# Pair levels of the second mixer: only the later half of each pair of blocks as queries on TensorE, and half as many columns kept by VectorE

## The diff under test

For levels 1 to 7 the moving operand of each matmul is a view that takes only the later block of each pair: 64 columns instead of 128, in runs of l columns. The result is packed, 64 columns per chunk, into the first half of bank 2. The predicated copy takes mask, PSUM and PAIRS through matching views, 256 columns instead of 512. The stationary operand, the number of matmuls and all waits are as before, and level 0 is unchanged.

```diff
--- before.py
+++ after.py
@@ -1842,6 +1842,10 @@
 
             return i or 2
 
+        def later(x, o):
+
+            return x.rearrange("p (m two l) -> p m two l", two=2, l=1 << (o - 1))[:, :, 1]
+
         def scores_of(i, n):
             return PS[:, FOX_BANK[i], FOX_COL[i]:FOX_COL[i] + n]
 
@@ -1861,7 +1865,11 @@
                         pe.wait_ge(*kept(h - 1, 7))
                 for c in range(TT):
                     cols = slice(c * P, (c + 1) * P)
-                    m = pe.matmul(PS[:, 2, cols], left[:, cols], right[:, cols], start=True, stop=True)
+                    if o:
+                        out, x = PS[:, 2, c * P // 2:(c + 1) * P // 2], later(right[:, cols], o)
+                    else:
+                        out, x = PS[:, 2, cols], right[:, cols]
+                    m = pe.matmul(out, left[:, cols], x, start=True, stop=True)
                 m.then_inc(*pair_mm.up(h, o))
 
             def level(h, o):
@@ -2167,8 +2175,17 @@
                     dve.wait_ge(*kept(h, o - 1))
                 elif h:
                     dve.wait_ge(*o_mm(h - 1))
-                dve.copy_predicated(PAIRS[:, :, :], LEVELS[:, o:o + 1].bitcast(U32).to_broadcast([P, TT, P]),
-                                    PS[:, 2].rearrange("p (c t) -> p c t", t=P)).then_inc(*kept.up(h, o))
+                if o == 0:
+                    dve.copy_predicated(PAIRS[:, :, :], LEVELS[:, 0:1].bitcast(U32).to_broadcast([P, TT, P]),
+                                        PS[:, 2].rearrange("p (c t) -> p c t", t=P)).then_inc(*kept.up(h, o))
+                    return
+                l = 1 << (o - 1)
+                m = P // (2 * l)
+                mask = LEVELS[:, o:o + 1].bitcast(U32).rearrange("p c (m two l) -> p c m two l", two=2, l=l)[:, :, :, 1]
+                dve.copy_predicated(PAIRS[:, :, :].rearrange("p c (m two l) -> p c m two l", two=2, l=l)[:, :, :, 1],
+                                    mask.to_broadcast([P, TT, m, l]),
+                                    PS[:, 2, 0:S // 2].rearrange("p (c m l) -> p c m l", c=TT, l=l)) \
+                    .then_inc(*kept.up(h, o))
 
             def level(h, o):
                 if o < 7:
```

## The program it belongs to

```python
def step(state, xs):                      # one chunk of tokens
    qt, kt, it, bt = xs                   # bt: cumulative log decay
    diff = bt[:, :, :, None, :] - bt[:, :, None, :, :]
    decay = jnp.exp(jnp.where(mask, diff, -jnp.inf))
    a = jnp.einsum('bhtd,bhsd,bhtsd->bhts', qt, kt, decay)
    o_intra = jnp.einsum('bhts,bhsv->bhtv', a, it)
    o_inter = jnp.einsum('bhtd,bhdv->bhtv', qt * jnp.exp(bt), state)
    ...
```

## The kernel as it stood

| | before |
|---|---|
| device time, median of 3 | 3066.3 us (3065.56 to 3073.03) |
| profiled execution | 3070.84 us, its span 3069.4 us |
| PE busy | 2944.0 us (96%) |
| PEld busy | 2381.5 us (78%) |
| DVE busy | 1127.0 us (37%) |
| ACT busy | 1064.5 us (35%) |
| POOL busy | 1237.9 us (40%) |

### Its profile

How to read it: one execution, slowest core, us unless ns; L and a number is a source line. 1 busy time by engine, 2 the same in 40 slices (tenths; PEclk the granted TensorE clock), 3 DMA queues, 4 the chain that set the end, 5 groups by cost and what they waited for, 6 DMA issues and landing times.

```text
span 3069.4 us, 33375 instructions
## 1 busy us (share of the span) xinstructions
PE 2944.0 (96%) x13720; PEld 2381.5 (78%) x13720; DVE 1127.0 (37%) x2052; ACT 1064.5 (35%) x1429; POOL 1237.9 (40%) x932
## 2 busy tenths in 40 slices
PE   7999998999999999999999989999989999899998
PEld 6888876766887888877888778888868877778886
DVE  7344026964224311014220166666641141232201
ACT  3222134344344322223222345445432253432221
POOL 2454433232225344443444423434424435444442
PEclk9999999899999999999999999999999999999999
DMA  6454222111112122221222212212212322222221
GB/s 254 190 210 187 95 83 78 56 55 63 55 55 96 69 96 96 96 96 69 96 96 96 96 66 80 72 69 83 69 55 96 110 81 98 83 79 99 97 96 69
DMA packets 41848, 290.77 MB, mean 95 GB/s; under 512 B 4576, under 2 KB 6880, under 8 KB 9568
## 3 DMA queue, kind: packets, MB, share of 16 engines
q1 hardware_dynamic: 36320, 257.17, 23.4%
q10 hardware_dynamic: 5376, 31.46, 2.6%
HBM read 286.52 MB, written 2.10 MB: 94 GB/s over the span
## 4 chain that ended last, share of the span: by engine, by line
PE 89%; DVE 5%; ACT 3%; issue 1%; DMA 1%; POOL 1%; SPq 0%; DVEq 0%; ACTq 0%
PE PS L208 25%; PE PS L210 25%; PE PS L209 25%; PE PS L1864 2%; PE PS L629 1%; PE PS L1651 1%; PE PS L2445 1%; POOL WLO L194 1%; PE PS L1880 1%; PE PS L573 1%; PE PS L1120 1%; PE PS L401 1%; PE PS L1417 1%; PE PS L1623 1%; ACT WHI L181 1%
## 5 line engine op out<-in xcount | busy, mean ns | idle before, releaser
L194 POOL TENSOR_TENSOR WLO<-RAW,WHI 128x512 fp32r<-128x512 f32 x928 | 1237.7, 1365 | 1794.0 <-ACT WHI L181 1794.0
L208 PE MATMUL PS<-AHI,WHI 128*128 128x512 f32 (+1 forms) x2472 | 976.3, 395 | 29.1 <-DVE ALO L362 11.5
L210 PE MATMUL PS<-AHI,WLO 128*128 128x512 f32 (+1 forms) x2472 | 949.5, 384 | 0.0
L209 PE MATMUL PS<-ALO,WHI 128*128 128x512 f32 (+1 forms) x2472 | 949.2, 384 | 0.0
L181 ACT ACTIVATE WHI<-RAW 128x2048 fp32r<-128x2048 f32 x232 | 443.7, 1913 | 502.8 <-DMA RAW<-in_weights 481.5
L208 PEld LDWEIGHTS PS<-AHI,WHI 128*128 128x128 f32 x2472 | 469.4, 190 | 140.7 <-issue 32.5
L209 PEld LDWEIGHTS PS<-ALO,WHI 128*128 128x128 f32 x2472 | 469.7, 190 | 92.4 <-issue 6.7
L210 PEld LDWEIGHTS PS<-AHI,WLO 128*128 128x128 f32 x2472 | 468.8, 190 | 93.1
L208 PE MATMUL PS<-HHI,WHI 128*128 128x512 f32 x704 | 274.5, 390 | 0.3 <-DVE MOD L637 0.3
L210 PE MATMUL PS<-HHI,WLO 128*128 128x512 f32 x704 | 274.6, 390 | 0.0
L209 PE MATMUL PS<-HLO,WHI 128*128 128x512 f32 x704 | 274.6, 390 | 0.0
(11 more groups left out here) (416 smaller groups left out, 3449.0 us busy)
## 6 DMA issues: line engine op xcount, KB each, us to landing
RAW<-in_weights SPq DMA_DIRECT2D x232, 1024.0 KB, 4.8
MW<-in_w_mod ACTq DMA_DIRECT2D x10, 2560.0 KB, 9.8
MWF<-in_w_mod SPq DMA_DIRECT2D x8, 1024.0 KB, 15.3
MW<-in_w_mod SPq DMA_DIRECT2D x1, 2560.0 KB, 27.9
X<-in_xT SPq DMA_DIRECT2D x1, 2048.0 KB, 14.0
out_xT<-X ACTq DMA_DIRECT2D x8, 256.0 KB, 2.0
MEMT<-in_memT ACTq DMA_DIRECT2D x1, 1024.0 KB, 5.1
MASKB<-in_consts ACTq DMA_DIRECT2D x1, 576.0 KB, 3.7
```

The source lines that it names most:

```text
L194: m = pool.tensor_tensor(WLO[:, n % SLOTS, cols], RAW[:, n % SLOTS, cols], WHI[:, n % SLOTS, cols].bitcast(F32), ALU.subtract)
L208: pe.matmul(out, WHI[:, slot, cols], hi, start=first, stop=False)
L209: pe.matmul(out, WHI[:, slot, cols], lo, start=False, stop=False)
L210: return pe.matmul(out, WLO[:, slot, cols], hi, start=False, stop=last)
```

## A guess before measuring

The prediction took TensorE to bound the mixer, with VectorE's copy waiting for it. From 3066.3 us it took 1.8 (level matmuls) and 1.0 (waits for the copy), giving 3063.5, and said 3064.3 us, range 3056 to 3069.

## On the chip

About level: a run takes 0.16% more time than it did.

The kernel with the change takes 3074.93 us (median of 20 runs, 3069.13 to 3077.83). The kernel before, run 20 times in the same comparison, takes 3069.05 us (3065.56 to 3073.6). The ratio is 1.0016, 95% interval 1.001 to 1.0022. That is slower by 5.9 us in the medians and by 4.9 us by the ratio, where 2 us faster had been forecast, and outside the range of 3056 to 3069 us. It is still a change of less than 0.3%.

A forecast was written before the change was run, and what follows sets the result against it.

The forecast's parts named there:

- The sum: Whole kernel: 3066.3 us less 1.8 and 1.0 us of savings gives 3063.5 us, stated as 3064.3 us.
- what slower would need: Lower granted clock with TensorE half as filled, or a predicated copy slow on short runs; chance of slower 0.04.
- the class within 0.3%: Whole kernel: the time changes by no more than 0.3% either way; chance 0.81.
- That half the columns would hardly make TensorE's matmuls faster: Mixer's level matmuls: one column costs what 128 do, 0.107 beside 0.111 us, so halving saves at most 0.004 us per record.
- the first of the two reasons given: Level matmuls: the load of 128x128 f32 weights, or some other price per record, already sets the pace.
- The saving of TensorE over the level matmuls: Mixer's level matmuls: at most 0.004 us on each of 448 records, 1.8 us in all.
- The copy: VectorE's predicated copy in the mixer: falls from 0.744 to about 0.414 us, 18 us less work, mostly off the path.
- The waits of TensorE for the copy: Mixer: TensorE waits 3.7 us in 3 waits for VectorE's copy, of which 1 us comes back.
- The anchor: Starting time of the kernel before, from which the savings were taken: 3066.3 us.

The follow-up runs named there:

- run 20: Not a label of a run: part of "run 20 times", said of the kernel before, unchanged, in the same comparison; median 3069.05 us.
- TensorE's part alone: Against the kernel before, TensorE multiplies half the columns, written where the full product had them; VectorE copies all 512 columns as before: 3070.85 us, ratio 1.0003.

## Afterwards

### Why the prediction was wrong

**The main cause.** The whole change is slower mainly because TensorE's granted clock falls from 1.00 to 0.50 in the last of the mixer's eight heads. There are no projections left to put between some of the levels, TensorE waits for VectorE, and with the change it streams half the columns in the levels. In the trace after the change it spends 10.2 us at the lower level there and the last head takes 44.3 us; before, the clock holds at 1.00 and the head takes 41.3 us. These 3.0 us are 0.0010 of the kernel, the lower end of what was measured (1.001 to 1.0022), and 3.0 of the 4.9 us by the ratio. In the mean of 20 executions the kernel spends 143.5 us at the lower clock; executions of the kernel before, in other comparisons, spend 127 to 129. With three idle matmuls added where TensorE waited, the clock held, the head took 40.1 us, the mean time at the lower clock was 128.2 us, and the kernel stood at 0.9984 (0.9976 to 0.9993) of the kernel before instead of 1.0016 (1.001 to 1.0022).

**The step that failed.** The sum counted only savings and put the price of the clock at nothing; it measured 3.7 us behind level 5 of the last head (19.1 us instead of 15.4, at 10.2 us of half clock). The prediction named a lower granted clock, with TensorE half as filled, as what slower would need. It then dropped it with "neither shows in the trace" and gave slower 4 in 100. That was a wrong inference: the trace before can't show what the clock does with half the columns. The trace before did show where to look. In the last head four stretches in a row, from 2232.5 to 2242.5 us, had TensorE busy only 2.02, 1.32, 2.13 and 1.05 of 2.5 us. The prediction looked at the clock in stretches of 50 us in heads 0 to 6, where TensorE is busy all the time, and not in the head where it waits. The size of such a price could have been estimated from rows too: behind level 5 TensorE is busy for some 12.7 of 15.4 us, and every 2 us at half clock cost up to 1 us there. The 1.0016 lies in the class within 0.3%, which had 81 in 100; what came out wrong is the time, and its side of the kernel before.

The Trainium skill says in "TensorE: Matmul & The Clock Gate", section "What's actually happening", that a hardware monitor sets the clock to one of two levels by how busy TensorE has been recently. By that rule the thinner head could lose its clock; the traces here agree on the two levels, 1.00 and 0.50. The busy share of the records did not tell whether it falls. In the 10 us ahead of the point where the fall begins, TensorE was busy 6.84 us after the change, more than the 6.52 us of the kernel before, which kept 1.00. With the last head back at full width and the other seven halved it was busy 6.53 us, and the clock fell for 3.4 us. By what half the columns bring the fall the runs don't show. What they show is that with half width in the last head all three traces had 10.2 us at the lower level there, and with full width the three traces had none, none and 3.4 us. A kernel with weights of 64 columns as well had 3.4 us.

**That half the columns would hardly make TensorE's matmuls faster: right, and for the first of the two reasons given (the weight load, or a price per record).** The steady pitch of the level's records stayed at 0.111 us. With the stationary operand cut to 64 columns as well, which leaves out half of the pairs, it fell to 0.058 us. So the load of 128 columns of f32 weights set the pace. The Trainium skill gives in "TensorE: Matmul & The Clock Gate", section "LDWEIGHTS (loading the stationary operand)", the weights' columns divided by 1.2 as the load's nanoseconds: an estimated 107 ns for 128 columns and 53 ns for 64. The traces are near it, with 111 and 58 ns.

**Terms that were too large.** The saving of TensorE over the level matmuls was put at 1.8 us, as 0.004 us on each of 448 records. There is no such difference of pitch. The 0.111 us of the level's records and the 0.107 us of records with one moving column are means over a group, and the latter has a short first step; from then on the one-column records are 0.112 us apart too. What half the columns do save is the step from the first to the second record of a level's group of eight, 0.108 to 0.055 us. Such a group is then 0.04 to 0.05 us shorter, 0.88 to 0.84 us to the next matmul in some places, but the work behind it takes part of that back, and where a projection follows, the group is not shorter (1930.10 to 1930.91 us after, 1927.16 to 1927.96 before). Heads 0 to 6, free of the fall, became 0.5 us shorter in the trace (398.1 to 397.6 us). The copy was put at 0.414 us, the time of another operation on 256 columns; it took 0.523. The waits of TensorE for the copy fell from 3.7 to 2.6 us, by 1.1 where 1.0 was forecast. Part of this is luck, for some of the waits fell where the clock was low; with the narrow copy alone and the clock at 1.00 they fell to 2.8 us.

**What VectorE's part is worth.** With the narrow copy alone, and full matmuls, the kernel took 3063.28 us, 0.9983 (0.9974 to 0.9991) of the kernel before. The last head explains 1.1 us of these 5. The rest is not explained by any changed code, though the interval's end, 0.9991, is 2.8 us. In its trace, and in the others, stages that the change doesn't touch differ by some us from execution to execution (the mixer started at 1811.8 to 1820.5 us, the part behind it took 809.4 to 813.9 us), and the clock's short falls differ in them.

**The anchor.** The sum started from 3066.3 us, the median of three runs. Twenty runs of the same kernel gave 3069.05. This alone put the centre 2.75 us too low. With it the forecast would have been 3067.05 and the range would have ended at 3071.75, still below the measured 3074.93.

**What stays open.** With only the last head halved, and with TensorE's part alone, the traces show the same fall (about 10 us at the lower clock, last head 44.1 and 45.0 us). Yet these kernels stood at 1.0001 (0.9992 to 1.001) and 1.0003 (0.9994 to 1.0012), less slow than the whole change, and their mean time at the lower clock was 132.2 and 130.4 us, not 143.5. Their intervals hold a loss of 3 us, but hardly more. In the traces of before and after, which differ by 6.9 us, 4.4 us of the difference lie in stages without changed code, and heads 0 to 6 gained 0.5. Filling the waits, and leaving the matmuls wide with the copy narrow, both brought the ratio some 0.0032 below that of the whole change, about 10 us, where the last head explains 4.2 and 4.1. One trace per kernel can't say in how many executions the fall comes, nor where it is made up for, and the whole change was not timed again beside the experiments. So the fall in the last head is shown as a cause of the loss, by taking it away; its price in an average execution, whether it makes up all of the loss, and the rest of the 16 us more at the lower clock, are not shown.

### What to carry to other kernels

A change that makes matmuls narrower saves next to nothing where the weight load sets their pitch; compare with rows of the smallest moving operand and of the same weights before counting columns. Where TensorE waits between such matmuls, less work can cost time, because the granted clock may fall: look at the clock and at TensorE's busy time in stretches of a few us in the sparsest part of the changed stage, not in its mean. A few idle matmuls in the waits can be worth more than the work that was saved. Here it was as good to change the copy alone and leave the matmuls wide: 0.9983 beside 0.9984.

### What the runs showed of the hardware

- Matmul records with f32 weights of 128 columns had a steady pitch of 0.111 to 0.112 us, with 128, 64 and one moving column alike; with weights and moving operand of 64 columns, 0.058 us.
- With 64 moving columns the second record of a group started 0.055 us after the first, with 128 columns 0.108 us.
- Ahead of a group of 64-column loads, behind loads of 128 columns, the weight path stood idle 0.35 us, with the wait ending at the issue.
- A predicated copy of 256 f32 columns through strided views took 0.523 us, against 0.744 for 512 contiguous ones.
- In the mixer's last head the granted clock was at 0.50 for 10.2 us in each of three traces with half the columns there, and for 0, 0 and 3.4 us in three with all of them. With three matmuls put into the waits it stayed at 1.00. The busy time ahead did not tell them apart: with 6.52 of the 10 us ahead busy it stayed, with 6.84 it fell.
- At 0.50, eight f32 matmul records of 512 columns took 4.61 us instead of 2.39.
